# Reordering GpSimd's weight splits and renumbering weight slots in the Strassen-like MLP loop of a two-layer trunk

## The chip, the cores and the metric

One Trainium2 chip, one NeuronCore (core 0). The metric is device microseconds of one execution of the whole kernel. TensorE is called PE here, VectorE DVE, ScalarE ACT, GpSimd POOL, and SyncE, which issues the transfers, SP.

## The reference

Two decoder layers on a sequence of 1024 tokens of 1024 channels, all in float32. Layer 0 mixes with sparse attention and a gated recurrence, layer 1 with a conv/RG-LRU branch and windowed attention. Each layer ends in the same MLP, and the change lies almost wholly in it:

```python
for layer in range(DEPTH):
    ...
    x = x + mix
    h = rms_norm(x, norm_mlp_g[layer])
    x = x + jnp.square(jax.nn.relu(h @ mlp_w_up[layer])) @ mlp_w_down[layer]
return x
```

`mlp_w_up` is 1024 x 4096, `mlp_w_down` 4096 x 1024.

## The kernel before

Float32 accuracy is made from three matmuls in the fast type fp32r: every operand is split in a high part (rounded by ACT into `w_hi` or `uo_hi`) and a low part (the rest, subtracted by POOL or DVE into `w_lo` or `uo_lo`), and `products` issues high x high, high x low and low x high. A weight is thus ready for PE once `w_lo` is written, which the semaphore `w_ready` counts.

The MLP goes over the 4096 hidden channels in eight groups of 512 (`MLP_ITERS`). A first group is written out apart, six groups run in a hardware loop on every engine (`Fori(1, S_ITERS)`, i = 1 to 6), and a last one (`group(S_ITERS, True)`) is followed by `down_last`. Both matrix products of a group are done with seven half-size products in place of eight (Strassen's scheme). In one loop iteration PE issues seven products of the up projection, which this text calls U0 to U6 (`product(0, ...)` to `product(6, ...)`), and seven of the down projection, D0 to D6 (`downs(i, S_SLOTS)`), 24 matmuls of 128 x 128 by 512 columns each. The 14 weights are numbered in the same order, and their sums and differences come from POOL: `summed` makes s1 and two more for the up side, and for the down side in this order

- `raws[2] - raws[0]` in place, once the down pieces 2 and 0 have landed,
- d2 = `raws[3] - raws[2]`, once piece 3 has landed,
- d1 = `raws[1] - d2`, and d0 = `d2 - raws[0]`.

`low(before + k, slot, source)` is the split of the iteration's k-th weight (k = 1 to 7 up, 8 to 14 down): it waits until ACT has written the high part, then subtracts. `down_lows` holds the low parts of the down weights in order, with the low parts of four activation operands (`operand_low`, line 949) between them. All wait for each other only through POOL's program order and the counters.

The four staging buffers `raws[0]` to `raws[3]` hold the up pieces first and then the down pieces. SP issues all transfers in one written order. After the streams of activations that U3 and U5 read, it has

```python
for r, n in ((1, 5), (0, 6), (2, 6), (3, 7)):
    sp.wait_ge(w_ready, before + n)
    load_down(i, r)
sp.wait_ge(up_done, ups + 4)
stream(5, 1, (uo_hi[1], uo_lo[1]))
```

so down piece 3 is fetched after the low part of up weight 7, which is the last reader of `raws[3]`, and the last activation stream (read by the second half of U5) is issued behind it.

Split weights live in slots of `w_hi`/`w_lo`. `UP_SLOTS`, `S_SLOTS` and `FIRST_SLOTS` say which slot each product reads; the float32 sums lie in the `w_lo` half of their slot (`w_sum`). `LAST_SLOTS` and `slot_of` do this for the last group and for the projection weights of layer 1. DVE adds the down products into the residual (`add_sums`, L2642) and makes and splits the activation sums: L2725 (square), L2673 and L2649 (sums), L2675 and L2646 (differences), and L2626 (`low`, three times) are its eight instructions an iteration whose inputs all lie in SBUF. The others read PSUM. D1 needs the second `low` of DVE, D3 needs the second `operand_low` of POOL (`LOW_COUNT`).

Of the kernel before, what the change touches and what calls it, by code (L numbers as in the profile page):

```python
# [76 lines left out]
def build(nc, a, inv_freq, out):  # L77
    with ExitStack() as ctx:
# [214 lines left out]
        LAST_SLOTS = (1, 5, 3, 4)  # L293

        def slot_of(n):
# [6 lines left out]
            if n < U_OUT1:  # L302
                return (0, 2, 3, 1)[(n - U_MIX1) % 4]
# [182 lines left out]
        FIRST_SLOTS, S_SLOTS = (0, 4, 1, 2, 3, 1, 4), (3, 4, 1, 0, 2, 3, 4)  # L486
        UP_SLOTS = (0, 2, 1, 3, 4, 0, 2)
# [57 lines left out]
        def last_uses(n):  # L545

            for first, layer in ((U_MLP0, 0), (U_MLP1, 1)):
                j = n - (first + MLP_UNITS - 4)
                if 0 <= j < 4:
                    return [(w_ready, first + MLP_UNITS - 4)] if j == 1 else [(up_done, up_base(layer, S_ITERS) + (3, 0, 4, 5)[j])]  # L550
# [347 lines left out]
        def _(pool):  # L898
# [31 lines left out]
            def split_mlp(layer):  # L930
# [20 lines left out]
                def down_lows(i, order, slots):  # L951
                    low(order + 2, slots[1], fp32(slots[1]))
# [10 lines left out]
                def first_group():  # L963
# [28 lines left out]
                    low(n0 + 5, FIRST_SLOTS[0], d1)  # L992
                    down_lows(0, n0 + 4, FIRST_SLOTS)

                def group(i, last=False):
# [9 lines left out]
                    pool.wait_ge(down_done, downs + 20)  # L1005
# [16 lines left out]
                    low(before + 7, UP_SLOTS[6], raws[3])  # L1022
                    if last:
                        return
# [7 lines left out]
                    summed(raws[2], raws[2], raws[0])  # L1032
                    down_landed(3)
                    pool.wait_ge(sums_ready, sums + 5)
                    pool.wait_ge(up_done, ups + 3)
# [5 lines left out]
                    pool.wait_ge(sums_ready, sums + 7)  # L1041
                    low(before + 8, S_SLOTS[0], d1)
# [223 lines left out]
        def _(act):  # L1266
# [219 lines left out]
            def mlp(layer):  # L1486
# [93 lines left out]
                def group(i, last=False):  # L1580
# [30 lines left out]
                    act.wait_ge(raw_landed[3], 32 * i + (l0[3] + 16))  # L1611
                    weights(UP_SLOTS[6], raws[3])
                    product_done(3)
                    act.wait_ge(x_added, S_SUMS * i + g0)
                    s.activation(bank_pair(BANK_Z), bank_pair(BANK_Y), ACT.Copy).then_inc(products_read, 1)  # L1615
                    product_done(4)
                    positive(BANK_X, 0, 0)
                    if last:
                        last_unit(0)
                        last_unit(1)  # L1620

                        def rounded(n, r, c):
                            act.wait_ge(quarters_done, quarters + n)
                            part = slice(2 * c, 2 * c + 2), slice((1 - r) * HT, (2 - r) * HT)
                            s.activation(u_hi[:, part[0], part[1]], u_new[:, part[0], part[1]], ACT.Copy).then_inc(u_hi_ready, 1)

                        rounded(C11_DONE, 0, 0)
                        last_unit(2)
                        product_done(6)
                        positive(BANK_Y, 1, 0)  # L1630
                        rounded(C22_DONE, 1, 1)
                        last_unit(3)
                        rounded(C12_DONE, 1, 0)
# [1882 lines left out]
```

## Time and profile before

| | |
|---|---|
| median of 3 runs | 2469.03 us (2462.97 to 2472.46) |
| the profiled execution | 2469.03 us, span 2467.3 us |
| two MLP loops of six iterations | 459.85 and 460.60 us |
| one iteration | 76.6 us |
| granted TensorE clock, mean | 0.982 |

The profiled execution's own time is the median of the runs. Its span begins with its first instruction and ends with its last; 1.7 us lie around it. Line numbers are those of the kernel before. Times in the rows count from the start of the span.

### The profile page before, as it was taken

To read this page: it belongs to the slowest core of one execution; us is meant where nothing else is said; L and a number is where in the kernel's file an instruction comes from. 1 tells how busy PE (TensorE), PEld (TensorE's weight loads), DVE (VectorE), ACT (ScalarE), POOL (GpSimd) and SP (SyncE) were. 2 spreads that over 40 slices of the span, in tenths; PEclk is the share of its full clock that TensorE was granted. 3 is DMA by queue.
4 is the path that set the end of the run, shared out by engine and by line. 5 is a ranking of instruction groups with operands and counts; after the bars stand their busy time and mean duration, and the time that the engine had idled before them with its cause. 6 is when DMAs were issued, how large, how long until landed. Compare 5 with 4: busy or idle time off the path is not lost.

```text
span 2467.3 us, 31091 instructions
## 1 busy us (share of the span) xinstructions
PE 2353.8 (95%) x10833; PEld 1903.7 (77%) x10833; DVE 1692.2 (69%) x2334; ACT 1150.0 (47%) x1875; POOL 1519.8 (62%) x767
## 2 busy tenths in 40 slices
PE   8989998888999999999999999969899999999999
PEld 6778875556888788888888777857687888888887
DVE  6888878988876555775558556676557555775574
ACT  4556887756645432333323455354354333333331
POOL 3212334899862588988898422164327888888891
PEclk9999998999999999999999999989999999999999
DMA  5311122004001345333454322240114345333442
GB/s 163 90 48 43 43 77 60 1 18 137 10 27 44 128 154 170 127 111 128 145 170 131 105 94 46 60 126 14 52 33 155 137 153 169 112 110 135 153 153 85
DMA packets 167355, 241.56 MB, mean 98 GB/s; under 512 B 27529, under 2 KB 110546, under 8 KB 167250
## 3 DMA queue, kind: packets, MB, share of 16 engines
q1 hardware_dynamic: 160786, 233.65, 29.5%
q10 hardware_dynamic: 6464, 6.56, 0.9%
q8 instruction: 60, 0.98, 0.2%
q14 instruction: 45, 0.37, 0.0%
HBM read 204.25 MB, written 26.21 MB: 93 GB/s over the span
## 4 chain that ended last, share of the span: by engine, by line
PE 34%; POOL 25%; issue 16%; DVE 13%; ACT 7%; DMA 4%; SPq 1%; POOLq 1%; ACTq 0%; DVEq 0%
POOL w_lo L936 10%; PE ps L2850 8%; PE ps L2852 8%; PE ps L2851 8%; POOL w_sum L943 5%; POOL w_raw L943 3%; ACT signs L1703 3%; DMA w_raw<-in_mlp_w_down 3%; POOL uo_lo L949 2%; POOL PL L1159 2%; PE ps L2843 1%; POOL cl L1201 1%; POOL w_lo L923 1%; DVE ps L2397 1%; DVE ps L2295 1%
## 5 line engine op out<-in xcount | busy, mean ns | idle before, releaser
L936 POOL TENSOR_TENSOR w_lo<-w_raw,w_hi 128x1024 fp32r<-128x1024 f32 x148 | 374.1, 2544 | 97.2 <-ACT w_hi L1491 59.9
L923 POOL TENSOR_TENSOR w_lo<-w_raw,w_hi 128x1024 fp32r<-128x1024 f32 x61 | 155.7, 2553 | 366.7 <-ACT w_hi L1726 350.0
L2850 PE MATMUL ps<-h_hi,w_hi 128*128 128x512 f32 x776 | 312.1, 402 | 0.0
L2850 PE MATMUL ps<-w_hi,uo_hi 128*128 128x512 f32 x784 | 306.7, 391 | 2.9 <-DVE h_lo L2695 1.1
L2852 PE MATMUL ps<-w_hi,uo_lo 128*128 128x512 f32 x784 | 305.3, 389 | 0.0
L2851 PE MATMUL ps<-w_lo,uo_hi 128*128 128x512 f32 x784 | 305.2, 389 | 0.0
L2852 PE MATMUL ps<-h_hi,w_lo 128*128 128x512 f32 x776 | 304.5, 392 | 0.0
L2851 PE MATMUL ps<-h_lo,w_hi 128*128 128x512 f32 x776 | 304.2, 392 | 0.0
L2642 DVE TENSOR_TENSOR x_res<-ps,x_res 128x1024 f32<-128x1024 f32 x224 | 263.0, 1214 | 53.4 <-PE ps L2852 46.6
L1491 ACT ACTIVATE w_hi<-w_raw 128x1024 fp32r<-128x1024 f32 x143 | 145.7, 1050 | 109.1 <-POOL w_raw L943 100.5
L2850 PEld LDWEIGHTS ps<-w_hi,uo_hi 128*128 128x128 f32 x784 | 147.2, 188 | 40.3 <-DVE x_res L2642 8.3
L3026 PE MATMUL ps<-h_lo,w_hi 128*128 128x512 f32 x448 | 174.3, 389 | 0.0
L3025 PE MATMUL ps<-h_hi,w_hi 128*128 128x512 f32 x448 | 174.3, 389 | 0.0
L3027 PE MATMUL ps<-h_hi,w_lo 128*128 128x512 f32 x448 | 174.3, 389 | 0.0
L936 POOL TENSOR_TENSOR w_lo<-w_sum,w_hi 128x1024 fp32r<-128x1024 f32 x56 | 149.2, 2676 | 39.8 <-ACT w_hi L1491 37.7
L2852 PEld LDWEIGHTS ps<-h_hi,w_lo 128*128 128x128 f32 x776 | 146.7, 189 | 31.8
L2852 PEld LDWEIGHTS ps<-w_hi,uo_lo 128*128 128x128 f32 x784 | 147.2, 188 | 30.8
L2850 PEld LDWEIGHTS ps<-h_hi,w_hi 128*128 128x128 f32 x776 | 147.1, 190 | 30.3 <-issue 2.4
L2851 PEld LDWEIGHTS ps<-h_lo,w_hi 128*128 128x128 f32 x776 | 147.0, 189 | 30.0 <-issue 1.9
L2851 PEld LDWEIGHTS ps<-w_lo,uo_hi 128*128 128x128 f32 x784 | 147.2, 188 | 29.7
L2719 DVE TENSOR_TENSOR ps<-ps,ub 128x1024 f32<-128x1024 f32 x14 | 17.3, 1233 | 206.3 <-ACT ps L1615 206.3
L1494 ACT ACTIVATE uo_hi<-u_all 128x1024 fp32r<-128x1024 f32 x56 | 59.3, 1058 | 174.0 <-DVE u_all L2649 83.0
(439 smaller groups left out, 5954.7 us busy)
## 6 DMA issues: line engine op xcount, KB each, us to landing
uo_hi<-scr_h SPq DMA_DIRECT2D x82, 512.0 KB, 3.8
uo_lo<-scr_h SPq DMA_DIRECT2D x82, 512.0 KB, 4.7
w_raw<-in_mlp_w_up SPq DMA_DIRECT2D x64, 512.0 KB, 3.6
w_raw<-in_mlp_w_down SPq DMA_DIRECT2D x64, 512.0 KB, 4.0
w_raw<-in_even_w_in SPq DMA_DIRECT2D x23, 512.0 KB, 3.9
x_res<-in_x SPq DMA_DIRECT2D x16, 512.0 KB, 8.2
t<-xg SPq DMA_DIRECT2D x120, 64.0 KB, 2.0
scr_h<-h_hi SPq DMA_DIRECT2D x12, 512.0 KB, 7.5
```

The costliest lines, as they stand in the source:

```text
L923: g.tensor_tensor(w_lo[:, k, :], w_raw[:, n % 2, :], w_hi[:, k, :].bitcast(F32), ALU.subtract).then_inc(w_ready, 1)
L936: g.tensor_tensor(w_lo[:, slot, :], source, w_hi[:, slot, :].bitcast(F32), ALU.subtract) \
L943: g.tensor_tensor(out_, in0, in1, op).then_inc(sums_ready, 1)
L1491: s.activation(w_hi[:, slot, :], source, ACT.Copy).then_inc(w_hi_ready, 1)
L1703: s.activation(signs[:, 0:w], keys, ACT.Sign, bias=tkc[:, q - 2:q - 1], accum_out=cnt[:, q - 2:q - 1]).then_inc(level_counted, 1)
L2642: ins = v.tensor_tensor(dst, ps[:, bank:bank + 2, :], dst, ALU.add)
L2850: t_.matmul(out_, ah, bh, start=first, stop=False)
L2851: t_.matmul(out_, ah, bl, start=False, stop=False)
L2852: return t_.matmul(out_, al, bh, start=False, stop=last)
L3025: t_.matmul(out_, ah, bh, start=begins and k == 0, stop=False, skip_group_check=not begins)
L3026: t_.matmul(out_, ah, bl, start=False, stop=False, skip_group_check=not begins)
L3027: ins = t_.matmul(out_, al, bh, start=False, stop=k == 3, skip_group_check=not begins)
```

## The change

Nothing is computed differently and no instruction or transfer is added or dropped. Weight slots 1 and 2 change places in part of the tables. On POOL, inside the loop, the low part of up weight 7 moves behind the first down sum, and the low part of down weight 8 moves from between d1 and d0 to behind d0. The wait before s1 asks for 16 down quarters of the iteration before in place of 20 (the end of D3, not D4), and the wait before d2 for U1 in place of U2. On ACT, up weight 7 is rounded after the copy that follows U2, and activation operand 0 (L1494) before down weight 8. In the last group ACT's order is written anew: the rounding of quarter (1,1) comes ahead of the `positive` of bank Y, where it came behind it. On DVE, in the last group, the low part of quarter (1,1) comes ahead of the squaring of quarter (1,0). SP's and PE's programs are unchanged but for slot numbers.

```diff
-        LAST_SLOTS = (1, 5, 3, 4)
+        LAST_SLOTS = (2, 5, 3, 4)
...
-                return (0, 2, 3, 1)[(n - U_MIX1) % 4]
+                return (0, 1, 3, 2)[(n - U_MIX1) % 4]
...
-        FIRST_SLOTS, S_SLOTS = (0, 4, 1, 2, 3, 1, 4), (3, 4, 1, 0, 2, 3, 4)
-        UP_SLOTS = (0, 2, 1, 3, 4, 0, 2)
+        FIRST_SLOTS, S_SLOTS = (0, 4, 1, 2, 3, 1, 4), (3, 4, 2, 0, 1, 3, 4)
+        UP_SLOTS = (0, 2, 1, 3, 4, 0, 1)
...
-                    return [(w_ready, first + MLP_UNITS - 4)] if j == 1 else [(up_done, up_base(layer, S_ITERS) + (3, 0, 4, 5)[j])]
+                    return [(w_ready, first + MLP_UNITS - 4)] if j == 1 else [(up_done, up_base(layer, S_ITERS) + (2, 0, 4, 5)[j])]
...
                 def down_lows(i, order, slots):
+                    low(order + 1, slots[0], fp32(slots[0]))
                     low(order + 2, slots[1], fp32(slots[1]))
...
-                    low(n0 + 5, FIRST_SLOTS[0], d1)
                     down_lows(0, n0 + 4, FIRST_SLOTS)
...
-                    pool.wait_ge(down_done, downs + 20)
+                    pool.wait_ge(down_done, downs + 16)
...
-                    low(before + 7, UP_SLOTS[6], raws[3])
                     if last:
+                        low(before + 7, UP_SLOTS[6], raws[3])
                         return
...
                     summed(raws[2], raws[2], raws[0])
+                    low(before + 7, UP_SLOTS[6], raws[3])
                     down_landed(3)
                     pool.wait_ge(sums_ready, sums + 5)
-                    pool.wait_ge(up_done, ups + 3)
+                    pool.wait_ge(up_done, ups + 2)
                     summed(d2, raws[3], raws[2])
                     down_landed(1)
                     pool.wait_ge(sums_ready, sums + 6)
                     pool.wait_ge(up_done, ups + 4)
                     summed(d1, raws[1], d2)
-                    pool.wait_ge(sums_ready, sums + 7)
-                    low(before + 8, S_SLOTS[0], d1)
                     pool.wait_ge(up_done, ups + 5)
                     summed(d0, d2, raws[0])
...
-                    act.wait_ge(raw_landed[3], 32 * i + (l0[3] + 16))
-                    weights(UP_SLOTS[6], raws[3])
                     product_done(3)
                     act.wait_ge(x_added, S_SUMS * i + g0)
                     s.activation(bank_pair(BANK_Z), bank_pair(BANK_Y), ACT.Copy).then_inc(products_read, 1)
+                    act.wait_ge(raw_landed[3], 32 * i + (l0[3] + 16))
+                    weights(UP_SLOTS[6], raws[3])
...
                     if last:
...
+                        for n, (r, c) in enumerate(((0, 0), (1, 1), (1, 0), (0, 1))):
+                            if n == 1:
+                                last_unit(2)
+                            if n >= 2:
+                                product_done(n + 4)
+                                positive((BANK_Y, BANK_Z)[n - 2], r, c)
+                            if n == 2:
+                                last_unit(3)
+                            act.wait_ge(quarters_done, quarters + (C11_DONE, C22_DONE, C12_DONE, C21_DONE)[n])
...
-                        rounded(C11_DONE, 0, 0)
-                        last_unit(2)
-                        product_done(6)
-                        positive(BANK_Y, 1, 0)
-                        rounded(C22_DONE, 1, 1)
-                        last_unit(3)
-                        rounded(C12_DONE, 1, 0)
-                        product_done(7)
-                        positive(BANK_Z, 0, 1)
-                        rounded(C21_DONE, 0, 1)
                         return
+                    act.wait_ge(quarters_done, quarters + C22_DONE)
+                    operand(0, quarter(1, 1))
                     act.wait_ge(sums_ready, sums + 7)
                     weights(S_SLOTS[0], fp32(S_SLOTS[0]))
-                    act.wait_ge(quarters_done, quarters + C22_DONE)
-                    operand(0, quarter(1, 1))
...
+                    last_low(2, 1, 1)
                     squared(C12_POSITIVE, BANK_Y, 1, 0)
-                    last_low(2, 1, 1)
```

## Rows read from the trace of the kernel before

**Rows 1.** The page: busy time of the engines, share of the span, instructions.

```profile
PE 2353.8 (95%) x10833; PEld 1903.7 (77%) x10833; DVE 1692.2 (69%) x2334; ACT 1150.0 (47%) x1875; POOL 1519.8 (62%) x767
```

**Rows 2.** Busy time by stretch: both loops (six iterations each), and one iteration.

```profile
880.74:1340.59 459.85, 458.91 (x2017) 377.52 (x2016) 294.26 (x198) 162.43 (x163) 394.69 (x157) 1.00 0.41 137
1917.10:2377.70 460.60, 459.80 (x2023) 378.56 (x2022) 290.40 (x198) 163.13 (x163) 398.42 (x158) 1.00 0.41 137
957.33:1033.93 76.60, 76.30 (x336) 62.68 (x335) 49.24 (x33) 26.94 (x28) 65.59 (x27) 1.00 0.41 137
```

**Rows 3.** Timeline of PE: start, duration, instruction; first matmuls of U5, D0 and D3, last of D2.

```profile
984.53 0.39 PE L3025 MATMUL ps<-uo_hi,w_hi 128*128 128x512 f32 x1
...
995.41 0.39 PE L2850 MATMUL ps<-w_hi,uo_hi 128*128 128x512 f32 x1
...
1011.59 0.39 PE L2852 MATMUL ps<-w_hi,uo_lo 128*128 128x512 f32 x1
1012.27 0.49 PE L2850 MATMUL ps<-w_hi,uo_hi 128*128 128x512 f32 x1 [0.30 <-POOL uo_lo L949]
```

**Rows 4.** Who waited for whom on POOL in the first loop: total, times, longest.

```profile
POOL w_lo L936 <- ACT w_hi L1491: 34.4, 18, 3.2
POOL w_raw L943 <- DMA w_raw<-in_mlp_w_down: 18.7, 6, 3.4
```

**Rows 5.** Timeline of POOL in the iteration of rows 3, to the wait of D3.

```profile
966.32 7.10 POOL L936 TENSOR_TENSOR w_lo<-w_raw,w_hi 128x1024 fp32r<-128x1024 f32 x3
976.87 2.39 POOL L943 TENSOR_TENSOR w_raw<-w_raw,w_raw 128x1024 f32<-128x1024 f32 x1 [3.44 <-DMA w_raw<-in_mlp_w_down]
979.42 2.41 POOL L943 TENSOR_TENSOR w_sum<-w_raw,w_raw 128x1024 f32<-128x1024 f32 x1 [0.17 <-POOL w_raw L943]
...
985.56 2.40 POOL L936 TENSOR_TENSOR w_lo<-w_sum,w_hi 128x1024 fp32r<-128x1024 f32 x1 [1.17 <-ACT w_hi L1491]
987.92 3.38 POOL L943 TENSOR_TENSOR w_sum<-w_sum,w_raw 128x1024 f32<-128x1024 f32 x1
992.47 5.76 POOL L936 TENSOR_TENSOR w_lo<-w_sum,w_hi 128x1024 fp32r<-128x1024 f32 x2 [1.17 <-ACT w_hi L1491]
1001.43 2.41 POOL L936 TENSOR_TENSOR w_lo<-w_raw,w_hi 128x1024 fp32r<-128x1024 f32 x1 [3.20 <-ACT w_hi L1491]
...
1009.73 2.41 POOL L949 TENSOR_TENSOR uo_lo<-u_all,uo_hi 128x1024 fp32r<-128x1024 f32 x1
```

**Rows 6.** Timeline of DVE in the same iteration: its instructions on SBUF alone.

```profile
985.99 3.05 DVE L2725 SCALAR_TENSOR_TENSOR u_all<-u_all 128x1024 f32<-128x1024 f32 x1
...
999.43 1.22 DVE L2626 TENSOR_TENSOR uo_lo<-uo_sum,uo_hi 128x1024 fp32r<-128x1024 f32 x1
...
1001.71 3.21 DVE L2626 TENSOR_TENSOR uo_lo<-ub,uo_hi 128x1024 fp32r<-128x1024 f32 x1
```

**Rows 7.** Timeline of SP: down pieces 0 and 2, piece 3, last activation stream.

```profile
971.24 0.95 SPq L792 DMA_DIRECT2D w_raw<-in_mlp_w_down  x2
973.59 0.37 SPq L792 DMA_DIRECT2D w_raw<-in_mlp_w_down  x1
979.29 0.34 SPq L797 DMA_DIRECT2D uo_hi<-scr_h  x1
```

**Rows 8.** Issue to landing (last number, us): down piece 1 alone, the stream.

```profile
w_raw<-in_mlp_w_down SPq DMA_DIRECT2D x1, 512.0 KB, 3.6
uo_lo<-scr_h SPq DMA_DIRECT2D x1, 512.0 KB, 4.6
```

**Rows 9.** Last group of layer 0: ACT's roundings, DVE's low part, PE's next matmul.

```profile
1375.56 1.06 ACT L1625 ACTIVATE u_hi<-u_new 128x1024 fp32r<-128x1024 f32 x1 [1.10 <-DVE u_new L2725]
...
1377.47 1.04 ACT L1625 ACTIVATE u_hi<-u_new 128x1024 fp32r<-128x1024 f32 x1
...
1378.55 2.64 DVE L2714 TENSOR_TENSOR u_lo<-u_new,u_hi 128x1024 fp32r<-128x1024 f32 x1 [0.67 <-ACT u_hi L1625]
...
1381.29 0.47 PE L2850 MATMUL ps<-w_hi,u_hi 128*128 128x512 f32 x1 [2.45 <-issue]
```

More of the change, by code:

```diff
@@ L1620, in group @@
                         last_unit(1)
-                        def rounded(n, r, c):
-                            act.wait_ge(quarters_done, quarters + n)
+                        for n, (r, c) in enumerate(((0, 0), (1, 1), (1, 0), (0, 1))):
[7 more added lines that the diff above has]
+                            act.wait_ge(quarters_done, quarters + (C11_DONE, C22_DONE, C12_DONE, C21_DONE)[n])
                             part = slice(2 * c, 2 * c + 2), slice((1 - r) * HT, (2 - r) * HT)
                             s.activation(u_hi[:, part[0], part[1]], u_new[:, part[0], part[1]], ACT.Copy).then_inc(u_hi_ready, 1)
-                        rounded(C11_DONE, 0, 0)
-                        last_unit(2)
-                        product_done(6)
-                        positive(BANK_Y, 1, 0)
-                        rounded(C22_DONE, 1, 1)
-                        last_unit(3)
-                        rounded(C12_DONE, 1, 0)
-                        product_done(7)
-                        positive(BANK_Z, 0, 1)
-                        rounded(C21_DONE, 0, 1)
                         return
+                    act.wait_ge(quarters_done, quarters + C22_DONE)
+                    operand(0, quarter(1, 1))
                     act.wait_ge(sums_ready, sums + 7)
                     weights(S_SLOTS[0], fp32(S_SLOTS[0]))
-                    act.wait_ge(quarters_done, quarters + C22_DONE)
-                    operand(0, quarter(1, 1))
                     product_done(6)
```

## The prediction

> **What bounds the kernel now.** I read the page first, then the busy time by stretch, the timelines of PE, POOL, DVE and SP over one loop iteration, and the waits on POOL. PE is busy for 95% of the span [rows 1], and in the two loops for 918.7 of 920.5 us [rows 2]; the change lies in these loops, 12 iterations in all. A product of 24 matmuls takes 5.44 us (from U5 at 984.53 to D0 at 995.41 are two, 10.88 us, [rows 3]), so 14 of them need 76.2 us of an iteration's 76.6 [rows 2]. What is left is one wait of some 0.45 us: D3 could start a matmul step of 0.23 us after 1011.59, at 1011.82, and starts at 1012.27, released by POOL's `operand_low` [rows 3], which ended at 1012.14 [rows 5]. So the loops can gain 0.45 x 12 = 5 us at most, and POOL, busy for 65.6 us of 76.6 [rows 2], already ends the only wait. The reader should look at POOL's idle time: it is what a reordering of POOL can spend. Its 11 us are a wait of 3.44 us for a transfer, waits of 1.17, 1.17 and 3.20 us for ACT's roundings [rows 4, 5], small ones.
>
> One more thing has to be seen. A DVE instruction with all inputs in SBUF takes 1.22 us when POOL is idle (999.43) and 3.05 or 3.21 us when POOL is inside an instruction (985.99, 1001.71) [rows 6]. The one at 1001.71 ends at 1004.92, which is 1.08 us after POOL's instruction of 1001.43 to 1003.84 [rows 5, 6]. In turn, POOL's instruction that begins while DVE is waiting takes 3.38 us, not 2.40 (987.92), and the pair at 992.47 takes 5.76, not 4.75 [rows 5]. So DVE's waits for the end of POOL's current instruction, and POOL's next one is lengthened by 1.0 us. The Trainium skill, SBUF — State Buffer, section "SBUF: two separate sides", calls the port pair that both use an exclusive lock, which is held for a whole instruction. The rows agree. By that rule each of DVE's eight such instructions costs POOL 1 us unless it falls into an idle gap of POOL's: with the idle time gone, all eight would be paid.
>
> **The change, part by part.**
>
> *Slots.* The swap of slots 1 and 2 only changes which counters guard a write. D4's end is no longer asked before s1, nor U2's before d2. Both had long passed: d2 begins 0.17 us after its own predecessor, which waited for a transfer [rows 5]. For the layer 1 projections and the last units every slot's last reader is still done long before. Cost nothing; cover: the waits were not the last to end. If they had been, D3 instead of D4 would be 5.44 us of freedom, for a wait that nobody has.
>
> *Up weight 7 behind the first down sum.* Before, POOL ran low 5, 6 and 7 in one go from 966.32, 2.37 us each, so low 6 ended at 971.06 and low 7 at 973.4. SP issued down pieces 0 and 2 at 971.24 and 971.7 (behind low 6) and piece 3 at 973.59 (behind low 7) [rows 5, 7], and POOL waited until 976.87 for pieces 0 and 2. All three were in flight together, so one gap covered them. Now POOL waits from 971.06 to about 976.9, makes the sum until 979.3, then low 7 until 981.7, and only then may SP issue piece 3, at 981.8. A lone piece lands in 3.6 us [rows 8]. From the landing to POOL's start I add 0.8: piece 2, issued at 971.7, had POOL start 5.1 us later, while the three shared the engines. So piece 3 is usable at 986.2, with 985.4 and 986.9 (5.1 in place of 4.4) as ends. By the fit of the Trainium skill, DMA: Bandwidth & Descriptors, section "Anatomy of one DMA — SWDGE (gpsimd) path", about 2.0 us plus the bytes at 436 GB/s, half a megabyte takes an estimated 3.2 us; by it the piece is usable 0.4 us earlier. The row of 3.6 is of this kernel's own transfer and is used. DVE's square (L2725) asks at 985.99 [rows 6], before piece 3 is usable, and goes first, so d2 begins at 987.1 and not at 979.42. PE does not need low 7 itself until U6 at 989.97.
>
> *Low 8 behind d0.* POOL loses its two waits of 1.17 us on ACT, since ACT can round while POOL makes d0, but low 8, on which D0 waits, now has d0 (2.4 us) in front of it.
>
> *The sum on POOL.* From the start of d2 to the end of the `operand_low` that D3 waits for are ten instructions: d2, d1, d0, low 8 to 11, `operand_low`, low 12, `operand_low`. Ten times 2.39 (the rows' 2.37 to 2.41) is 23.9; own waits of 0.16 between sums, 0.4; and DVE's collisions, five if POOL has no gap (L2626, L2673, L2675, L2626, L2626) at 1.05, 5.3. That is 29.6, so from 987.1 to 1016.7, where before it was 1012.14: 4.5 us late. PE sees part of it earlier: low 8 ends at 987.1 + 4 x 2.39 + 0.3 + 1.05 = 998.0, and D0 wants it at 995.41, so D0 waits some 2.5 us, and D3 the rest. Between D3's release and the next low 6 POOL waited for nothing and still does, so it comes around just as late as PE, and nothing is caught up: the loss is paid in every iteration. I take 4.1: 0.4 off, because pieces 0 and 2 no longer share the engines with piece 3, which may let the first sum start up to 0.8 us earlier. Ends of the range: piece usable at 985.4 with the square behind d2, and three collisions, 985.4 + 24.3 + 3.2 = 1012.9, 0.8 late; piece at 986.9 and one more collision, 5.6 late. I lean to the upper half, because POOL without gaps has to meet DVE every time.
>
> *The stream behind piece 3.* SP waits for low 7 ahead of the last activation stream. It was issued at 979.29; now at 982.3. Its second half lands 4.6 us after issue [rows 8], 982.7 + 4.6 = 987.3, and U5's second half, 12 matmuls after 984.53 [rows 3], wants it at 987.25. Before there were 3 us to spare, now none; with piece 3 just ahead of it (0.5 MB at the engines' pace, about 1.0 us) U5 waits up to 1.2 us. This wait is no addition: POOL is late by more.
>
> *ACT inside the loop.* U2 ends at 984.53 - 10.88 = 973.65 [rows 3]; a copy and the rounding of up weight 7 at about 1.05 us each [rows 9] end before 976, ahead of POOL's 979.3: nothing. Operand 0 goes ahead of down weight 8, which POOL now needs later: nothing, perhaps 0.3 us for DVE.
>
> *Last group, twice.* PE waits for DVE's low part of quarter (1,0), which ended at 1381.19, and started 0.1 us behind it; its rounding ended at 1378.51 [rows 9]. The new order: rounding of (1,1) until 1376.6 [rows 9], positive Y until 1377.6 while DVE makes the low part of (1,1), DVE's square until 1379.1 (1.22 each, [rows 6]), rounding of (1,0) until 1380.2. ACT's rounding of the last unit is 1.1 us later as well, and with it POOL's split of it, until 1381.2; DVE's low part waits for that and ends at 1382.3. That is 1.1 us more, of which I take 1.0, in each layer. Ends: 0 and 2. Nothing in the first groups changes.
>
> Sum against the profiled execution's own 2469.0 us, which is also the median of the runs: 12 x 4.1 + 2 x 1.0 = 51, so 2520.
>
> **Rivals.**
> - *Half the collisions* (chance 0.2). The transfer is late as computed, but DVE's instructions fall into POOL's two transfer gaps and POOL is only 1 to 2.5 us late. For it: before, POOL met only about half of the eight at a price. Against: the gaps lie from 971 to 977 and 982 to 986, where DVE has nothing but the square to run. 12 x 1.8 + 2 gives 2492.
> - *POOL absorbs it, not slower* (0.12). One mechanism: low 8 had 7.4 us to spare (985.56 + 2.4 = 987.96 against 995.41). If piece 3 arrives 3 us sooner than I say, that is, if the transfer is hidden by POOL's own sum and split, and d0's 2.4 us replace the 1.17 waits, D3's release stays at 1012.1 and the time at 2469. It decides at d2 starting before 983 or so; the 3.6 us of a lone transfer speak against it.
> - *Faster* (0.04). D3's 0.45 us and both waits in front of `down_last` (2.45 us, [rows 9]) vanish: 5 + 5 us, 2459. At 0.5% (12 us, about what a measurement of this kernel can tell from no change) this needs a further gain outside the loops.
> - *Worse than the sum* (0.12). The stream makes U5 late and DVE's chain with it, or the granted clock, 1.00 in the loops before [rows 2], falls with PE's new waits; at the span's mean of 0.982 the loops' 920 us would give 17 us: 2537.
> - The forecast itself: 0.52.
>
> The likeliest case alone gives 2505 to 2532. The range that leaves out little more than the "absorbed" and "faster" cases below and the far end above is 2482 to 2537. Slower by over 0.5%: 0.52 + 0.2 + 0.12, 0.84; within: 0.12; faster: 0.04.
>
> **What would show it.** Right: loop iterations of 80 to 81 us; POOL idle twice for a transfer, about 5.5 and 4 us, where it was 3.44 once, and hardly for ACT; SP's piece 3 issued 2.5 us behind the sum, not 2.4 us behind piece 2; D0 or D3 waiting for `w_lo` or `uo_lo`; d1 and d0 and most splits at 3.4 us. Wrong: iterations near 76.6 us with piece 3 landing before low 7 ends, or long idle time on POOL behind low 11, as at 1001.43. The largest doubt is how many of DVE's eight meet POOL.

## The result, and the profile after

The changed kernel takes 2505.07 us (median of 4 runs, 2502.04 to 2512.72) against 2467.47 us (4 runs of before on the same chip, 2462.97 to 2472.46): 37.6 us more, a ratio of 1.0156 with a 95% interval of 1.0127 to 1.0187. The forecast was 2520, 51 us more. The profiled execution took 2505.9 us with a span of 2504.2 us, which is 36.9 us over the span of before, at the same mean clock of 0.982. Line numbers below are those of each kernel's own text; L3019 to L3021 are the matmuls of U products, L2844 to L2846 those of D products, and the square is L2719.

The page: busy time of the engines, to be held against [rows 1].

```profile
PE 2359.2 (94%) x10833; PEld 1899.4 (76%) x10833; DVE 1701.2 (68%) x2334; ACT 1150.3 (46%) x1875; POOL 1558.0 (62%) x767
```

As many instructions as before on every engine, and POOL busy for 38 us more. The busy time by stretch (length, then busy us of PE, PEld, DVE, ACT and POOL, the granted clock, the DMA share and GB/s) for both loops and one iteration, against [rows 2]:

```profile
875.94:1354.85 478.91, 462.42 (x2018) 376.60 (x2017) 300.62 (x198) 162.44 (x163) 415.47 (x157) 1.00 0.39 132
1933.74:2412.24 478.50, 462.38 (x2018) 376.61 (x2017) 300.26 (x198) 162.20 (x163) 415.56 (x157) 1.00 0.39 132
1035.14:1115.11 79.97, 77.05 (x338) 62.77 (x337) 50.27 (x33) 27.10 (x28) 69.29 (x27) 1.00 0.38 131
```

The first loop is 19.1 us longer. The second window of [rows 2] begins 1.1 us ahead of the loop's first matmul; from matmul to matmul that loop took 459.4 us, so it is 19.0 us longer. That is 38.1 us over 12 iterations, 3.2 us each. Single iterations take 79.5 to 80.3 us. What PE waits for in the first loop (us in total, times, longest), and the rows of one iteration and of the two last groups:

```profile
PE ps L2844 <- POOL w_lo L936: 9.8, 6, 1.8
PE ps L3019 <- DMA uo_lo<-scr_h: 3.6, 6, 0.9
PE ps L2844 <- POOL uo_lo L949: 3.1, 6, 0.5
```

```profile
1065.90 0.50 PE L3019 MATMUL ps<-uo_hi,w_hi 128*128 128x512 f32 x1 [0.68 <-DMA uo_lo<-scr_h]
...
1076.05 0.49 PE L2844 MATMUL ps<-w_hi,uo_hi 128*128 128x512 f32 x1 [1.69 <-POOL w_lo L936]
...
1093.19 0.49 PE L2844 MATMUL ps<-w_hi,uo_hi 128*128 128x512 f32 x1 [0.55 <-POOL uo_lo L949]
...
1392.70 0.39 PE L3021 MATMUL ps<-h_hi,w_lo 128*128 128x512 f32 x1
1396.27 0.47 PE L2844 MATMUL ps<-w_hi,u_hi 128*128 128x512 f32 x1 [3.18 <-issue]
...
2450.06 0.39 PE L3021 MATMUL ps<-h_hi,w_lo 128*128 128x512 f32 x1
2454.36 0.76 PE L2844 MATMUL ps<-w_hi,u_hi 128*128 128x512 f32 x1 [3.90 <-issue]
```

So U5 waits for its stream, D0 for low 8, D3 for the second `operand_low`: beyond a step of 0.23 us these gaps are 0.84, 1.85 and 0.70 us in this iteration. Before there was only D3's 0.45 [rows 3]. The gap ahead of `down_last` is 3.57 and 4.30 us, where it was 2.85 and 2.57.

The cause is on POOL. Its waits in the first loop, against [rows 4], and its timeline in the iteration from 1035.14, against [rows 5]:

```profile
POOL w_raw L943 <- DMA w_raw<-in_mlp_w_down: 33.5, 6, 5.8
POOL w_sum L943 <- DMA w_raw<-in_mlp_w_down: 24.8, 6, 4.2
```

```profile
1044.12 4.75 POOL L936 TENSOR_TENSOR w_lo<-w_raw,w_hi 128x1024 fp32r<-128x1024 f32 x2
1054.55 2.39 POOL L943 TENSOR_TENSOR w_raw<-w_raw,w_raw 128x1024 f32<-128x1024 f32 x1 [5.68 <-DMA w_raw<-in_mlp_w_down]
1056.90 2.41 POOL L936 TENSOR_TENSOR w_lo<-w_raw,w_hi 128x1024 fp32r<-128x1024 f32 x1
1063.45 2.38 POOL L943 TENSOR_TENSOR w_sum<-w_raw,w_raw 128x1024 f32<-128x1024 f32 x1 [4.15 <-DMA w_raw<-in_mlp_w_down]
1065.99 3.18 POOL L943 TENSOR_TENSOR w_sum<-w_raw,w_sum 128x1024 f32<-128x1024 f32 x1 [0.16 <-POOL w_sum L943]
1069.14 3.39 POOL L943 TENSOR_TENSOR w_sum<-w_sum,w_raw 128x1024 f32<-128x1024 f32 x1
1072.69 9.94 POOL L936 TENSOR_TENSOR w_lo<-w_sum,w_hi 128x1024 fp32r<-128x1024 f32 x3 [0.16 <-POOL w_sum L943]
1082.59 3.39 POOL L936 TENSOR_TENSOR w_lo<-w_raw,w_hi 128x1024 fp32r<-128x1024 f32 x1
1085.94 2.41 POOL L949 TENSOR_TENSOR uo_lo<-u_all,uo_hi 128x1024 fp32r<-128x1024 f32 x1
...
1090.68 2.38 POOL L949 TENSOR_TENSOR uo_lo<-u_all,uo_hi 128x1024 fp32r<-128x1024 f32 x1
```

The reader is to see three things. POOL now waits twice in an iteration for a transfer, 9.8 us in all, and for ACT no more. Both waits are for pieces that SP may issue only when POOL itself has finished a low part, so POOL's round (69.3 us of work, 9.8 of these waits, and 0.8 in small ones) is closed in itself and is as long as the iteration. And d1, d0 and low 11 last 3.2 to 3.4 us and the lows 8 to 10 together 9.94, beside DVE's instructions on SBUF, against [rows 6]. In each of the twelve iterations eight of POOL's instructions take 3.2 to 3.4 us in place of 2.4, one for each of DVE's eight; before it was four, in one iteration seven. The first five of DVE's in the row:

```profile
1063.80 3.12 DVE L2719 SCALAR_TENSOR_TENSOR u_all<-u_all 128x1024 f32<-128x1024 f32 x1
1068.04 2.21 DVE L2620 TENSOR_TENSOR uo_lo<-u_all,uo_hi 128x1024 fp32r<-128x1024 f32 x1 [1.13 <-ACT uo_hi L1493]
...
1072.47 1.23 DVE L2667 TENSOR_TENSOR uo_sum<-u_all 128x1024 f32<-128x1024 f32 x1
1073.73 3.28 DVE L2669 TENSOR_TENSOR ub<-u_all,uo_sum 128x1024 f32<-128x1024 f32 x1
1077.13 3.23 DVE L2620 TENSOR_TENSOR uo_lo<-uo_sum,uo_hi 128x1024 fp32r<-128x1024 f32 x1
```

SP's issues of piece 3 and the second half of the stream, then their time to landing, against [rows 7, 8]:

```profile
1059.47 0.37 SPq L792 DMA_DIRECT2D w_raw<-in_mlp_w_down  x1
...
1060.40 0.42 SPq L797 DMA_DIRECT2D uo_lo<-scr_h  x1
```

```profile
w_raw<-in_mlp_w_down SPq DMA_DIRECT2D x1, 512.0 KB, 3.8
uo_lo<-scr_h SPq DMA_DIRECT2D x1, 512.0 KB, 5.5
```

Piece 3 goes out behind low 7 (which ended at 1059.31), lands at 1063.22, and d2 starts 0.2 us later.

### The profile page after: what moved, and what is told of

Read it like the earlier page. It is cut to its first block, busy times and chain, and to the rows that moved or that the text cites. A ratio compares the mean times of both kernels' runs of the same rounds, so it can differ in the third digit from the quotient of the medians.

```text
span 2504.2 us, 31079 instructions
## 1 busy us (share of the span) xinstructions
PE 2359.2 (94%) x10833; PEld 1899.4 (76%) x10833; DVE 1701.2 (68%) x2334; ACT 1150.3 (46%) x1875; POOL 1558.0 (62%) x767
## 4 chain that ended last, share of the span: by engine, by line
PE 31%; POOL 29%; issue 15%; DVE 11%; ACT 6%; DMA 6%; SPq 1%; POOLq 1%; ACTq 0%; DVEq 0%
POOL w_lo L936 14%; PE ps L2844 8%; PE ps L2846 7%; PE ps L2845 7%; DMA w_raw<-in_mlp_w_down 4%; POOL w_sum L943 4%; POOL uo_lo L949 4%; POOL w_raw L943 3%; ACT signs L1697 3%; POOL PL L1158 2%; POOL cl L1200 1%; PE ps L2837 1%; POOL w_lo L923 1%; DMA uo_lo<-scr_h 1%; DVE ps L2391 1%
## 5 line engine op out<-in xcount | busy, mean ns | idle before, releaser
L936 POOL TENSOR_TENSOR w_lo<-w_raw,w_hi 128x1024 fp32r<-128x1024 f32 x148 | 385.5, 2618 | 62.0 <-ACT w_hi L1280 37.3
L923 POOL TENSOR_TENSOR w_lo<-w_raw,w_hi 128x1024 fp32r<-128x1024 f32 x61 | 153.9, 2523 | 366.9 <-ACT w_hi L1720 345.8
L2844 PE MATMUL ps<-w_hi,uo_hi 128*128 128x512 f32 x784 | 308.0, 393 | 26.6 <-POOL w_lo L936 19.2
L2844 PE MATMUL ps<-h_hi,w_hi 128*128 128x512 f32 x776 | 312.3, 402 | 0.1
L2846 PE MATMUL ps<-w_hi,uo_lo 128*128 128x512 f32 x784 | 305.3, 389 | 0.0
L2846 PE MATMUL ps<-h_hi,w_lo 128*128 128x512 f32 x776 | 305.0, 393 | 0.0
L2636 DVE TENSOR_TENSOR x_res<-ps,x_res 128x1024 f32<-128x1024 f32 x224 | 262.9, 1215 | 53.2 <-PE ps L2846 46.5
L2844 PEld LDWEIGHTS ps<-w_hi,uo_hi 128*128 128x128 f32 x784 | 147.1, 188 | 68.8 <-issue 37.4
L936 POOL TENSOR_TENSOR w_lo<-w_sum,w_hi 128x1024 fp32r<-128x1024 f32 x56 | 169.0, 3036 | 11.6 <-ACT w_hi L1490 7.7
L3019 PE MATMUL ps<-h_hi,w_hi 128*128 128x512 f32 x448 | 174.3, 389 | 0.0
L3021 PE MATMUL ps<-h_hi,w_lo 128*128 128x512 f32 x448 | 174.3, 389 | 0.0
L2846 PEld LDWEIGHTS ps<-h_hi,w_lo 128*128 128x128 f32 x776 | 146.9, 189 | 31.9
L2846 PEld LDWEIGHTS ps<-w_hi,uo_lo 128*128 128x128 f32 x784 | 147.2, 188 | 31.0
L2844 PEld LDWEIGHTS ps<-h_hi,w_hi 128*128 128x128 f32 x776 | 147.3, 190 | 30.7 <-issue 2.4
```

The lines of the kernel that those rows point to most:

```text
L923: g.tensor_tensor(w_lo[:, k, :], w_raw[:, n % 2, :], w_hi[:, k, :].bitcast(F32), ALU.subtract).then_inc(w_ready, 1)
L936: g.tensor_tensor(w_lo[:, slot, :], source, w_hi[:, slot, :].bitcast(F32), ALU.subtract) \
L2636: ins = v.tensor_tensor(dst, ps[:, bank:bank + 2, :], dst, ALU.add)
L2844: t_.matmul(out_, ah, bh, start=first, stop=False)
L2846: return t_.matmul(out_, al, bh, start=False, stop=last)
L3019: t_.matmul(out_, ah, bh, start=begins and k == 0, stop=False, skip_group_check=not begins)
```

## Experiments

### The parts one by one

**low7_back**, the changed kernel with low 7 ahead of the first down sum again:

```diff
                     low(before + 6, UP_SLOTS[5], raws[0])
+                    low(before + 7, UP_SLOTS[6], raws[3])
...
                     summed(raws[2], raws[2], raws[0])
-                    low(before + 7, UP_SLOTS[6], raws[3])
```

> The changed kernel, but the low part of up weight 7 is made ahead of the first down sum again. Theory (down piece 3 is fetched a round trip too late, because its fetch waits for low 7): POOL waits for a transfer once an iteration, not twice, D0 no longer waits, and an iteration falls from 79.9 us to 76.6 to 77.3; total 2467 to 2478 us. Rival (the cost is d0 ahead of low 8, or the slots): it stays near 2505 us, 79 to 80 us an iteration.

Measured: 2475.77 us, ratio 1.0052 [1.0034, 1.0071]; iterations of 77.3 to 77.8 us. With this one line two thirds of the loss in the ratio are gone, and of the 3.2 us an iteration almost three quarters. What remains, 0.8 us an iteration, has its origin on ACT (timeline of POOL, low 7):

```profile
1049.65 2.39 POOL L936 TENSOR_TENSOR w_lo<-w_raw,w_hi 128x1024 fp32r<-128x1024 f32 x1 [5.23 <-ACT w_hi L1489]
```

ACT rounds up weight 7 behind the copy that waits for U2, so low 7 is late even in its old place, and piece 3 with it.

**low8_back**, the changed kernel with low 8 between d1 and d0 again:

```diff
                     summed(d1, raws[1], d2)
+                    pool.wait_ge(sums_ready, sums + 7)
+                    low(before + 8, S_SLOTS[0], d1)
...
                 def down_lows(i, order, slots):
-                    low(order + 1, slots[0], fp32(slots[0]))
```

> The changed kernel, but the low part of down weight 8 stands between d1 and d0 again. Theory (POOL's chain from d2 to the second operand_low is what counts, and its length does not depend on where low 8 stands in it): D0 waits less or not at all, D1 or D3 waits more, an iteration stays at 79.9 to 81 us; total 2505 to 2518 us. Rival (d0's 2.4 us in front of low 8 is the cost): D0's wait goes and 1.8 to 2.4 us an iteration with it; total 2476 to 2484 us.

Measured: 2507.73 us, ratio 1.0191 [1.0159, 1.0223]; iterations of 79.8 to 80.7 us. D0 no longer waits; D1 (0.9 to 1.4 us beyond a step) and D3 (1.7) do. The loss only moves to other products.

**low7_only**, the kernel before with nothing but low 7 behind the first down sum:

```diff
-                    low(before + 7, UP_SLOTS[6], raws[3])
                     if last:
+                        low(before + 7, UP_SLOTS[6], raws[3])
                         return
...
                     summed(raws[2], raws[2], raws[0])
+                    low(before + 7, UP_SLOTS[6], raws[3])
```

> The kernel before, with nothing changed but low 7 moved behind the first down sum. Theory (round trip): this alone gives the whole loss, and POOL keeps its two waits of 1.17 us for ACT, so an iteration takes 80 to 81.6 us; total 2505 to 2527 us. Rival (the move is hidden by POOL's idle time; it costs only together with low 8): 76.6 to 77.5 us, total 2467 to 2478 us.

Measured: 2520.68 us, ratio 1.0220 [1.0199, 1.0242]; iterations of 80.4 to 81.9 us. This line alone costs more than the whole change. Its iteration from 1043.14, D1 and D3:

```profile
1089.65 0.49 PE L2851 MATMUL ps<-w_hi,uo_hi 128*128 128x512 f32 x1 [2.16 <-DVE uo_lo L2627]
...
1102.33 0.49 PE L2851 MATMUL ps<-w_hi,uo_hi 128*128 128x512 f32 x1 [1.50 <-POOL uo_lo L949]
```

**slots_only**, the changed kernel with POOL's loop in the order of before and ACT's operand 0 behind down weight 8 again. What is left of the change is the slots and guards, ACT's late rounding of up weight 7, and the last group.

> The kernel before with the changed slots, the loosened waits, ACT's later rounding of up weight 7 and the new last group, but POOL's order in the loop and operand 0 on ACT as before. Theory: the slots cost nothing. Low 7 now waits for ACT's later rounding (some 2.5 us), and piece 3 is fetched that much later, which POOL's time to spare absorbs up to 0.5 us: an iteration of 76.6 to 77.2 us and 1 us more in each last group, total 2467 to 2477 us. Rival (the slots' new readers delay something): over 2485 us.

Measured: 2478.25 us, ratio 1.0059 [1.0042, 1.0076]; iterations of 77.3 to 77.5 us, a little more than expected. This leaves two candidates for 0.8 us an iteration, so ACT's order was tried alone.

**act7_late**, the kernel before with only ACT's order of up weight 7:

```diff
-                    act.wait_ge(raw_landed[3], 32 * i + (l0[3] + 16))
-                    weights(UP_SLOTS[6], raws[3])
                     product_done(3)
...
+                    act.wait_ge(raw_landed[3], 32 * i + (l0[3] + 16))
+                    weights(UP_SLOTS[6], raws[3])
```

> The kernel before with one thing else: in the loops ACT rounds up weight 7 after the copy that follows U2, as in the changed kernel. Theory (the 0.8 us per iteration that is left over before in low7_back and slots_only is this: low 7 ahead of the first down sum waits for ACT, and down piece 3 with it): low 7 waits some 5 us for ACT, d2 starts 1.5 us later for its transfer, iterations at 77.3 to 77.4 us, some 9 us more than before, ratio 1.003 to 1.004. Rival (the rest comes from the new slots and guards): iterations at 76.6.

Measured: 2472.61 us, ratio 1.0030 [1.0016, 1.0044]; iterations of 77.3 to 77.6 us, as in slots_only. POOL's low 7 and d2:

```profile
977.60 2.39 POOL L936 TENSOR_TENSOR w_lo<-w_raw,w_hi 128x1024 fp32r<-128x1024 f32 x1 [4.91 <-ACT w_hi L1491]
...
984.03 2.38 POOL L943 TENSOR_TENSOR w_sum<-w_raw,w_raw 128x1024 f32<-128x1024 f32 x1 [1.70 <-DMA w_raw<-in_mlp_w_down]
```

So the slots cost nothing in the loops, and ACT's order costs 0.8 us an iteration wherever low 7 stands in its old place. In the changed kernel POOL's wait for pieces 0 and 2 hides it.

**low8_only**, the kernel before with only low 8 behind d0 and ACT's operand 0 ahead of down weight 8:

```diff
-                    pool.wait_ge(sums_ready, sums + 7)
-                    low(before + 8, S_SLOTS[0], d1)
                     pool.wait_ge(up_done, ups + 5)
                     summed(d0, d2, raws[0])
                     pool.wait_ge(sums_ready, sums + 8)
+                    low(before + 8, S_SLOTS[0], fp32(S_SLOTS[0]))
```

> The kernel before with one thing else: low 8 on POOL behind d0, and with it ACT's rounding of operand 0 ahead of that of down weight 8. Theory (low 8 had 7 us to spare while piece 3 is early, so this half of the reordering costs nothing alone, and POOL loses two waits for ACT of 1.2 us): D3's wait of 0.45 us shrinks or goes, iterations 76.2 to 76.6 us, time 0 to 5 us below before. Rival (D1 waits for DVE's second low instead, as in low7_back, where its wait was 1.1 us): iterations at 77 us or more and 5 us above before.

Measured: 2461.02 us against 2465.75, ratio 0.9980 [0.9967, 0.9992]: this half of the reordering is a gain. The first loop, in which PE waits for nothing:

```profile
873.40:1331.02 457.62, 457.62 (x2017) 377.49 (x2016) 285.53 (x198) 162.69 (x163) 401.48 (x157) 1.00 0.41 138
```

**last_group_only**, the kernel before with only the last group's part of the change.

> The kernel before with only the last group's part of the change: ACT's new order of roundings and DVE's low part ahead of its squaring. Loops as before. Theory: the gap of PE in front of the last products, 2.85 us in layer 0 and 2.57 in layer 1, grows by 0.7 to 1.1 us in each, to 3.6 us, so 1.4 to 2.2 us in all, 2465.5 against 2463.8, which is less than the runs can tell. Rival (nothing: the changed kernel's longer gaps came from its late loops): gaps of 2.6 to 2.9 us.

Measured: 2469.03 us against 2466.02, ratio 1.0017 [1.0002, 1.0032]. The first matmul behind both gaps:

```profile
1381.08 0.76 PE L2846 MATMUL ps<-w_hi,u_hi 128*128 128x512 f32 x1 [3.15 <-issue]
...
2416.47 0.76 PE L2846 MATMUL ps<-w_hi,u_hi 128*128 128x512 f32 x1 [4.01 <-issue]
```

The gaps are 3.54 and 4.40 us, 0.7 and 1.8 more than before. But one profile doesn't show the size. In swap_lows, whose last group is that of before, the gaps are 3.54 and 3.84 us, and in slots_only, which has the new one, 1.72 and 4.32. Over all profiles of this study the two gaps together are 4.3 to 7.4 us in the five kernels with the group of before (mean 5.6) and 4.6 to 8.7 us in the nine with the new one (mean 7.2). That is 1.6 us more on average, with a larger scatter among kernels that have the same group.

### What sets the length of an iteration

**stream_first**, the changed kernel with the last stream ahead of piece 3 on SP:

```diff
-                    for r, n in ((1, 5), (0, 6), (2, 6), (3, 7)):
+                    for r, n in ((1, 5), (0, 6), (2, 6)):
...
                     stream(5, 1, (uo_hi[1], uo_lo[1]))
+                    sp.wait_ge(w_ready, before + 7)
+                    load_down(i, 3)
```

> The changed kernel with one thing else: SP issues the last activation stream (for the second half of U5) ahead of down piece 3, as soon as U3 has ended, and piece 3 when low 7 has ended, as in the changed kernel. Theory (POOL's chain from piece 3 on sets the iteration, U5's wait of 0.7 us lies inside its cover): U5's wait goes, D0's grows by the same 0.6 to 0.7 us to some 2.4 us, the iteration stays at 79.7 to 80.0 us and the time at 2505, within 3 us. Rival (the stream behind piece 3 is a loss of its own): 0.7 us less in each iteration, 79.2 us, and some 2496 us.

Measured: 2525.08 us, ratio 1.0242 [1.0226, 1.0257]. Both were wrong. U5's wait went, but in the iteration from 1039.82 piece 3, with 1 MB issued 1.3 and 1.6 us ahead of it, took 5.0 us to land in place of 3.8:

```profile
w_raw<-in_mlp_w_down SPq DMA_DIRECT2D x1, 512.0 KB, 5.0
```

Over the twelve iterations it took 3.5 to 5.2 us; in the four where it took under 3.6, d2 was held up instead by down pieces 0 and 2, of which the later took 5.6 to 6.8 us. On average d2 begins 0.7 us later than in the changed kernel, and an iteration (80.3 to 82.7 us) is 1.7 us longer. So a microsecond at this transfer costs more than a microsecond of the iteration; the next run shows why.

**after_swapped**, the changed kernel with the second `operand_low` ahead of low 12:

```diff
-                    low(order + 5, slots[4], raws[1])
                     operand_low(i, 5, 3, quarter(0, 0))
+                    low(order + 5, slots[4], raws[1])
```

> The changed kernel with one thing else: in the loops the second operand_low comes ahead of low 12, as in swap_lows. Theory (POOL's own round sets the iteration: 27 instructions, 69.3 us, and two waits for transfers, 9.9 us, which it orders itself through low 6 and low 7; PE only follows): POOL's instructions and waits stay the same, D3's wait of 0.7 us goes and D0's or U5's grows by as much, iteration 79.7 to 80.0, time within 3 us of 2505. Rival (PE's late D3 feeds back into POOL's round): D3's wait is gained, iteration 79.2, 2496 us.

Measured: 2526.17 us, ratio 1.0238 [1.0213, 1.0264]. Both were wrong again. Its first iteration takes 79.06 us, so D3's wait is gained, as the rival had it; from then on iterations take 81.0 to 82.7. POOL's own round did not get shorter with PE's (from d2 to the next d2 it was 79.7 us), so d2 comes later as PE counts, and falls behind DVE's square. Timeline of DVE, POOL and ACT, with PE's D1:

```profile
1144.24 1.23 DVE L2719 SCALAR_TENSOR_TENSOR u_all<-u_all 128x1024 f32<-128x1024 f32 x1
1144.51 3.17 POOL L943 TENSOR_TENSOR w_sum<-w_raw,w_raw 128x1024 f32<-128x1024 f32 x1 [4.18 <-DMA w_raw<-in_mlp_w_down]
...
1151.05 1.06 ACT L1490 ACTIVATE w_hi<-w_sum 128x1024 fp32r<-128x1024 f32 x1 [4.49 <-POOL w_sum L943]
1152.01 1.01 ACT L1588 ACTIVATE u_all<-ps 128x1024 f32<-128x1024 f32 x1
...
1153.54 9.06 POOL L936 TENSOR_TENSOR w_lo<-w_sum,w_hi 128x1024 fp32r<-128x1024 f32 x3 [0.16 <-POOL w_sum L943]
1154.31 2.70 DVE L2667 TENSOR_TENSOR uo_sum<-u_all 128x1024 f32<-128x1024 f32 x1
...
1163.81 0.49 PE L2844 MATMUL ps<-w_hi,uo_hi 128*128 128x512 f32 x1 [2.02 <-DVE uo_lo L2620]
```

In the changed kernel d2 began 0.35 us ahead of the square and ran 2.38 us; here it begins 0.27 us behind and runs 3.17. So d1 ends later (1151.0), ACT's rounding of it at 1151.05 too, and behind that in ACT's program the `positive` at 1152.01, for which DVE waits. Counted from d2, that is 7.5 us; in the changed kernel it is 6.7. DVE asks for `uo_sum` 0.8 us after POOL's low 8 has begun and not 0.2 us ahead of it, waits, and its second low comes so late that D1 waits 2.2 us beyond a step. The Trainium skill, SBUF — State Buffer, section "Who interferes with whom", says "Issue order, not op shape, decides who blocks." The trace agrees: the same square takes 3.12 us behind d2 and 1.23 us ahead of it. From here on POOL's round is not closed either: in the five iterations from 953.48 POOL waits 9.3 us for ACT's roundings of activations and 5.8 us for DVE, 3.0 us an iteration, which it does not in the changed kernel. This path through ACT and DVE is read from the times of one iteration; no run takes it away by itself.

**half_lows**, the changed kernel with two of DVE's three lows on half of their columns (the other half of these low parts is left out):

```diff
+                    if not isinstance(i, int) and e != 1:
+                        v.tensor_tensor(uo_lo[o][:, 0:1, :], source[:, 0:1, :], uo_hi[o][:, 0:1, :].bitcast(F32),
+                                        ALU.subtract).then_inc(u_ready, 1)
+                        return
```

> The changed kernel, but in the loops two of DVE's three low parts of activation sums (those on SBUF alone) are made for the first half of their columns only; the low part of the other half is left out. POOL's program and ACT's are untouched. Theory (each meeting of DVE and POOL costs POOL the time that DVE's instruction runs, 1.0 us for a whole one): both of these fall into POOL's chain from d2 to the second operand_low, each costs it 0.5 us less, so the iteration is 1.0 us shorter, 78.9 us, and the time 2493. Rival (POOL is slow for another reason, or the price does not depend on the length of DVE's instruction): iteration 79.9 and 2505.

Measured: 2521.66 us, ratio 1.0226 [1.0211, 1.0242], though POOL is busy for 395.87 us in the first loop and not for 415.47. Neither theory foresaw it. The waits of PE there:

```profile
PE ps L2848 <- DVE uo_lo L2624: 11.9, 6, 2.0
PE ps L3023 <- DMA uo_lo<-scr_h: 4.3, 4, 1.9
```

D1 waits in every iteration for DVE's second low, whose chain again asks just behind POOL's starts. The edit shifted the moments at which the two engines meet; that this weighed more than the work it saved is the reading that fits, not one that a run isolates. Why U5 is late by 1.8 and 2.1 us in two of the six iterations (pieces 0 and 2 landed some 2 us later there) stays open.

**third_low_half**, the same with `e == 2` in place of `e != 1`: only DVE's last low is halved, behind which DVE has nothing for D1 (half of the low part of operand 2 is left out).

> The changed kernel, but in the loops the last of DVE's three low parts (operand 2) is made for the first half of its columns only; the low part of the other half is left out. It is the instruction that runs beside low 11 and that lengthens it to 3.39 us; nothing of DVE that D1 needs comes behind it. Theory (POOL's own round sets the iteration, and the price of a meeting is the time that DVE's instruction runs): low 11 takes 2.9 us, POOL's round and the iteration are 0.5 us shorter, 79.4 us, time 2499. Rival (in half_lows the time rose although POOL had less to do, so POOL's round is not what counts): iteration 79.9 or longer, and 2505 or more.

Measured: 2500.33 us, ratio 1.0138 [1.0115, 1.0160], as the theory had it, though its interval overlaps that of the changed kernel. Low 11:

```profile
1080.13 2.87 POOL L936 TENSOR_TENSOR w_lo<-w_raw,w_hi 128x1024 fp32r<-128x1024 f32 x1
```

It takes 2.87 us and not 3.39, and nine of twelve iterations take 78.8 to 79.5 us. The other three take 80.5, 81.0 and 82.7 us, each with seven or eight matmul steps at half the clock; in only one of them is the square ahead of d2. Put together, from the timelines of POOL, DVE and PE (times from the first matmul of U0 to d2, to the square, and to the next U0):

| kernel | d2 begins | square begins | iteration |
|---|---|---|---|
| before | 21.4 to 22.9 | 28.66 | 76.2 to 76.9 |
| low8_only | 21.4 to 22.7 | 28.66 | 76.3 to 76.4 |
| act7_late, slots_only, low7_back | 24.9 to 25.4 | 28.66 | 77.3 to 77.8 |
| changed | 27.8 to 28.6 | 28.66 | 79.5 to 80.3 |
| third_low_half, 9 of 12 iterations | 27.7 to 28.4 | 28.66 | 78.8 to 79.5 |
| after_swapped, 11 of 12 iterations | 28.7 to 29.5 | 28.66 | 81.0 to 81.1, or 82.6 to 82.7 |

In the changed kernel the iteration is the time of d2 plus 51.64 to 51.69 us, in each of the twelve; in third_low_half's nine it is d2 plus 51.11 to 51.17. The difference is the 0.52 us that low 11 got shorter. In low8_back it is d2 plus 52.02 to 52.08. Such a sum holds only while the square comes behind d2 and no half-clock steps follow. In after_swapped the first iteration is d2 plus 50.84, the others d2 plus 52.0 to 52.4, or 53.2 to 53.9 with half-clock steps; in half_lows, which the table leaves out, iterations of 79.3 to 82.1 us are d2 plus 50.9 to 53.4.

### Giving back the one wait of before

**swap_lows**, the kernel before with the edit of after_swapped.

> The kernel before with one thing else: in the loops the second operand_low on POOL comes ahead of low 12, which D4 needs only 5.4 us later than D3 needs operand_low. Theory (the only wait of an iteration before is D3's for this operand_low, and POOL has 0.45 to 2.4 us to give at this place): the wait goes, iterations 76.15 to 76.25 us in place of 76.6, and 4 to 5 us (0.2%) less, so some 2459 against 2463.8. Rival (D4's weight or the square's collisions are late next): iterations at 76.6 and no change.

Measured: 2463.51 us against 2466.02, ratio 0.9986 [0.9976, 0.9996]. PE is busy all through an iteration, and eleven of twelve were of this length or within 0.02 us of it:

```profile
953.60:1029.77 76.17, 76.17 (x338) 62.99 (x336) 46.15 (x33) 27.06 (x27) 68.19 (x27) 1.00 0.40 138
```

The same edit gains where d2 has room and loses where it has not. Both swap_lows and low8_only beat the two kernels of this study, by 0.1 and 0.2%. They were not run together, and their intervals overlap, so which of the two is faster isn't shown. PE has at most 0.1 us an iteration left.

## Why the prediction was right, and where it missed

**What bounds, and which edit counts: right.** Moving low 7 behind a sum that waits for pieces 0 and 2 puts two transfers in a row that were in flight together; low7_only and low7_back show it from both sides. The two waits on POOL were forecast at 5.5 and 4 us and are 5.7 and 4.15. D0 and D3 wait, as was said, and the wait for ACT is gone.

**The chain from d2 to the second `operand_low`: right, but to the tenth only by luck.** Forecast 29.6 us with five meetings; measured 1063.45 to 1093.06, 29.6 us. There are six meetings, worth 5.6 us (0.8 in d1, 1.0 in d0, 2.8 in the lows 8 to 10, 1.0 in low 11, over 2.39 us each). The five that were forecast at 5.3 us cost 4.8, and own waits of 0.4 were under 0.1; the square, which the forecast had ahead of the chain, came into it with 0.8.

**When d2 starts: mis-sized.** It was put 29.8 us after U0 (987.1 less 957.33) and came at 27.8 to 28.6. Two terms did this. From landing to d2 I had added 0.8 us, read off a piece that had shared the engines, but that piece too was used 0.15 us after it landed (976.72 and 976.87); what it had was a longer flight. The term is 0.2. And the square was to go first, which put d2 0.9 us later (986.2 to 987.1); it came 0.05 to 0.85 us too late for that.

The sum took 4.1 us an iteration where 3.2 were measured: 11 of the 14 us between forecast and result. It would have been 4.5 without the 0.4 us that were taken off because the first sum might start sooner once its pieces don't share the engines with piece 3. Piece 3 did go out 0.3 us sooner than forecast on average (24.2 us after U0 and not 24.5), but not for that reason as far as is shown: the iteration of rows 5 is a late one, and in most iterations of before the first sum starts as early as in the changed kernel.

The forecast has the square ahead of d2 at the price of its 0.9 us alone. The runs in which that happened, stream_first and after_swapped, took 2525 and 2526 us, for the further waits told above: here too the forecast had a price too low.

**The stream: right.** U5 waits 0.5 to 1.0 us beyond a step, once 1.3, where up to 1.2 was said, and it is no addition: the twelve iterations follow d2 whatever U5 waited.

**Low 8 behind d0:** its sum charged it nothing by itself. Alone it gains 0.33 us an iteration (low8_only, against the mean of before, 76.61), in the changed kernel 0.3 (against low8_back, 80.08).

**Slots: right.** **ACT inside the loop:** nothing in this kernel, as was said, but only because POOL waits for pieces 0 and 2 there; with that cover gone it costs 0.8 us an iteration (act7_late). The cover's price wasn't given in the prediction.

**Last group: of the right size, as far as it can be told.** 2.0 us in all were forecast. The two profiles differ by 2.45 (0.72 and 1.73), and last_group_only has 2.5, but kernels with the same last group differ by 3 to 4 us from profile to profile; the average over all profiles is 1.6.

Loops and last groups make 40.6 us, the span grew by 36.9. The 3.7 us between are no effect of the change: the first loop begins 4.8 us sooner in this profile than in that of before, and in the two kernels that have nothing but an edit within the loops, low8_only and swap_lows, it begins 7.3 and 3.3 us sooner.

**The rivals.** "Half the collisions" can't be told from the forecast by the time, as 2506 lies midway between its 2492 and 2520. It fell by its mechanism: all eight of DVE's instructions lengthen one of POOL's, where the rival had them fall into gaps, and 5.6 us of that lie on the chain. This also settles the forecast's largest doubt. "POOL absorbs it" was said to decide at d2 before 983, which is 25.7 us after U0; the table has iterations of 77.3 us and more with d2 at 25.0 already, so the point lies at least 0.7 us earlier, and the changed kernel was some 3 us beyond it. "Worse" was closer than it looked: d2 was 0.05 to 0.85 us ahead of the square, and behind it wait iterations of 81.0 us and more.

## What to carry to other kernels

Before moving an instruction back, ask which buffer its end frees and what is fetched into that buffer: a transfer that lay beside another one may come to lie behind it. Then add up the engine's round, its work and those waits that it brings on itself; if that sum reaches the iteration, the other engines' waits are only its echo, and an edit elsewhere (after_swapped, stream_first) gains nothing. Where two engines take turns at one port, the order of two starts 0.3 us apart went with 1.2 to 1.5 us an iteration here, and with 2.4 to 3.0 where half-clock steps followed, so an edit that saves work may still lose; look at who started first before trusting a price per meeting.

## What the runs showed of the hardware

Matmul steps at half the clock came in several of the slower kernels, in groups of six to eight, behind waits of PE of 2.0 to 3.1 us beyond a step; other waits of that length, up to 3.2 us, had none behind them. Every iteration above 82 us has such a group, but so have iterations of 80.4 us in low7_only and 81.0 in stream_first. Two neighbours in after_swapped, by stretch (the granted clock is the number behind POOL's count):

```profile
1115.58:1198.18 82.60, 78.63 (x337) 63.90 (x336) 49.91 (x33) 27.18 (x27) 68.27 (x27) 0.98 0.38 127
1034.51:1115.58 81.07, 77.08 (x338) 62.77 (x336) 49.87 (x33) 27.18 (x27) 68.53 (x27) 1.00 0.38 129
```

Both have the wait of D1 of 2.2 us beyond a step. In the longer one seven matmul steps soon after it are 0.43 us and one 0.38, not 0.23, which is 1.2 GHz and not 2.4; together that is 1.6 us, about what lies between the two. Why the other stayed at full clock these rows don't show. The loops of the changed kernel, with waits up to 1.9 us, have no such steps.

The price of a meeting goes with the length of DVE's instruction: 2.41 us alone, 2.87 beside half a low, 3.39 beside a whole one. The time from issue to landing of piece 3 (512 KB) was 3.6 to 3.9 us in the changed kernel, where nothing was issued shortly ahead of it, and up to 5.2 us in stream_first behind 1 MB. The Trainium skill, DMA: Bandwidth & Descriptors, section "Anatomy of one DMA — SWDGE (gpsimd) path", has a fit for transfers that GpSimd issues, 2.0 us plus the bytes at 436 GB/s, an estimated 3.2 us for half a megabyte. The transfers here are issued by SP and take 0.4 to 0.7 us longer than that; the measurement decides, as it did in the prediction's sum.
